# Moving the loads and additions of row tiles 4 to 7, and the order of the last expert block's weight splits

## What was changed

The loads of row tiles 4 to 7, which followed the fourth weight chunk at once, are issued one tile each behind chunks 9, 11, 13 and 15. `add_experts` for them moves from ahead of the gate work into the four attention tiles of the first half. Their four squares on ACT move from ahead of the attention copies to behind the GELU of vg, with Z as scratch, and DVE waits for them ahead of the first convolution; POOL's `row_rstds` moves from ahead of the fifth vg chunk to ahead of the eighth conv0 chunk. In the expert stage the split of the last block's down weights (on ACT and DVE) moves from behind its own hidden transpose to ahead of the copies of the block before it.

```diff
--- before.py
+++ after.py
@@ -358,8 +358,9 @@
                                              ).then_inc(param["spb"], 16)
                                 sp.dma_start(cw[:], w_conv[bass.ds(L, 1)].rearrange("a p f j -> (a p) f j")
                                              ).then_inc(param["conv"], 16)
-                                for j in range(HT_, NT):
-                                    load_rows(j)
+                            late = n - 2 * RAW
+                            if late >= 0 and late % 2 == 0 and late // 2 < HT_:
+                                load_rows(HT_ + late // 2)
 
                     @block.gpsimd
                     def _(pool):
@@ -389,7 +390,7 @@
                                         pattern=[[0, GM_HEADS], [1, P]], channel_multiplier=-1).then_inc(sp_masked, 1)
                         for n in range(SPLIT, HALVES * NCHUNK):
                             half, (name, _, k, _) = n // NCHUNK, chunks[n % NCHUNK]
-                            if (half, name, k) == (0, "vg", 4):
+                            if (half, name, k) == (0, "conv0", 7):
                                 row_rstds(pool, link, slice(HT_, NT), sumsq, rstd_ready)
                             if (name, k) == ("conv0", 4):
                                 pool.wait_ge(head_ms, half + 1)
@@ -672,10 +673,6 @@
                             for i in range(HT_):
                                 tile_done(act, half, "v", i)
                                 tile_out(half, V[:, i, :], "v", i, ACT.Copy)
-                            if half + 1 < HALVES:
-                                for i in range(HT_):
-                                    act.wait_ge(sumsq, (half + 1) * HT_ + i)
-                                    square(half + 1, i, VG[:].rearrange("p i c -> p (i c)"))
 
                             def o_out(i):
                                 act.wait_ge(o_done, half * HT_ + i + 1)
@@ -700,6 +697,10 @@
                             for i in range(HT_):
                                 tile_done(act, half, "vg", i)
                                 tile_out(half, VG[:, i, :], "vg", i, ACT.Gelu_apprx_tanh, slice(0, GM_W))
+                            if half + 1 < HALVES:
+                                for i in range(HT_):
+                                    act.wait_ge(sumsq, (half + 1) * HT_ + i)
+                                    square(half + 1, i, Z[:].rearrange("p f t -> p (f t)"))
 
                             def conv_out(f):
                                 tile_done(act, half, f"conv{f}", 0)
@@ -761,9 +762,6 @@
                         dve.wait_ge(param["gain"], 16)
                         for k in range(KT):
                             hT_low(0, k, k)
-                        if L:
-                            for j in range(HT_, NT):
-                                add_experts(dve, link, YT[j], j, x_loaded[j], added)
                         dve.wait_ge(state_zero, 2)
                         if L == 0:
                             dve.wait_ge(const_ready, 1)
@@ -829,6 +827,8 @@
                                             link(ins)
                                     ins.then_inc(bank_read[6 + c], 1)
                                     mixer_read(dve, half, 6 + c, f"kv{i}")
+                                if L and half == 0:
+                                    add_experts(dve, link, YT[HT_ + i], HT_ + i, x_loaded[HT_ + i], added)
                             head_squares(HT_ - 1)
                             v.tensor_scalar(hs[:], hs[:], 1.0 / DV, EPS, ALU.mult, ALU.add).then_inc(head_ms, 1)
                             link(v.tensor_copy(state[:, 0], state[:, NCH]))
@@ -868,6 +868,7 @@
                                                 ALU.subtract).then_inc(conv_split, 1)
 
                             dve.wait_ge(param["conv"], 16)
+                            dve.wait_ge(sumsq, HALVES * HT_)
                             dve.wait_ge(kd_tr, 2 * half + 2)
                             conv(0)
                             dve.wait_ge(param["gla"], 16)
@@ -1490,13 +1491,17 @@
                                 a(spare[:], ones[:, 0:1], ACT.Silu).then_inc(table_set, 1)
                             act.wait_ge(h_tr, b + 1)
                             a(hbT_hi[:].rearrange("p m c -> p (m c)"), bk_h[:, 0:DX], ACT.Copy).then_inc(hbT_hi_ready, 1)
-                            for u in range(GU_UNITS, UNITS):
-                                high(u, s, i + 1, b + 1)
+                            if next_ahead:
+                                for u in range(GU_UNITS, UNITS):
+                                    high(u, s, i + 1, b + 1)
                             if second_ahead:
                                 for u in range(GU_UNITS):
                                     high(u, s, i + 2, b + 3)
                             if next_ahead:
                                 silu(1 - s, b + 2)
+                            if next_ahead and not second_ahead:
+                                for u in range(GU_UNITS, UNITS):
+                                    high(u, 1 - s, i + 1, b + 2)
                             if second_ahead:
                                 xT_high(b + 3)
                             act.wait_ge(unit_used[UNITS - 1], b + 2)
@@ -1557,8 +1562,9 @@
                             v.tensor_tensor(hbT_lo[:].rearrange("p m c -> p (m c)"), bk_h[:, 0:DX],
                                             hbT_hi[:].rearrange("p m c -> p (m c)").bitcast(F32), ALU.subtract
                                             ).then_inc(hbT_lo_ready, 1)
-                            for u in range(GU_UNITS, UNITS):
-                                low(u, s, b + 1)
+                            if next_ahead:
+                                for u in range(GU_UNITS, UNITS):
+                                    low(u, s, b + 1)
                             dve.wait_ge(yb_free[s], i + 1)
                             v.tensor_copy(idx_out[s][:], slot_row[:, bass.ds(b, 1)]).then_inc(out_set[s], 1)
                             if second_ahead:
@@ -1567,6 +1573,9 @@
                                     low(u, s, b + 3)
                             if next_ahead:
                                 hidden(1 - s, b + 2)
+                            if next_ahead and not second_ahead:
+                                for u in range(GU_UNITS, UNITS):
+                                    low(u, 1 - s, b + 2)
                             if second_ahead:
                                 xT_low(b + 3)
                             dve.wait_ge(unit_used[UNITS - 1], b + 2)
```

## The computation

```python
for l in range(2):
    h = rms_norm(x, attn_norm[l])
    q, k, v, g_out, gk_low, u, vg, x_in, b_gate, c_gate = split(h @ w_in[l])
    o_gla = gla_mixer(q, k, v, g_out, gk_low, w_gk_up[l], b_gk[l], gla_norm[l])   # gated linear attention
    o_gmlp = gmlp_mixer(u, vg, gmlp_norm[l], w_spatial[l], b_spatial[l])
    o_conv = conv_mixer(x_in, b_gate, c_gate, w_conv[l])
    x = x + concat([o_gla, o_gmlp, o_conv]) @ w_out[l]
    h = rms_norm(x, ffn_norm[l])
    x = x + hier_moe(h, ...)      # top-1 of 4 groups, then top-2 of its 8 experts; 32 experts of width 256
out = rms_norm(x, final_norm)
```

## The kernel as it stood

| | |
|---|---|
| median of 3 runs | 1652.49 us (1650.72 to 1653.18) |
| the profiled execution | 1650.34 us, span 1648.5 us |
| busy share PE, DVE, ACT, POOL | 90%, 62%, 53%, 39% |
| mixer of the second layer begins | about 798.5 us |
| one square of a row tile on ACT | 1.06 us, and 0.19 us to read its sum |
| the four squares of tiles 4 to 7, second layer | 882.57 to 887.2 us |
| one w_lo of 384 columns on POOL | 1.0 to 1.3 us |
| the two dn_hi and the two dn_lo of the last block | 2.00 us from 1591.43, 2.36 us from 1592.52 |

### Its profile

How to read it: one execution, slowest core, us unless ns; L and a number is a source line. 1 busy time by engine, 2 the same in 40 slices (tenths; PEclk the granted TensorE clock), 3 DMA queues, 4 the chain that set the end, 5 groups by cost and what they waited for, 6 DMA issues and landing times. The chain is left out here.

```text
span 1648.5 us, 23335 instructions
## 1 busy us (share of the span) xinstructions
PE 1481.6 (90%) x7558; PEld 1187.6 (72%) x7558; DVE 1020.8 (62%) x1444; ACT 881.0 (53%) x1395; POOL 642.7 (39%) x501
## 2 busy tenths in 40 slices
PE   7999999999669999999399999999993999999970
PEld 6877887777358887778387878878761788777750
DVE  2326321361879999999462442224448899999957
ACT  6623444331458788877363343523342788787842
POOL 5536345353323332222274544525522234322313
PEclk9999999999879999999699999999996999999985
DMA  6323233231579999997632232313335999999937
GB/s 210 84 51 93 69 91 90 55 87 58 200 271 354 379 380 373 359 371 272 243 112 68 63 107 73 98 53 76 104 110 187 340 361 364 367 374 378 371 132 307
DMA packets 139760, 335.31 MB, mean 203 GB/s; under 512 B 28176, under 2 KB 61232, under 8 KB 131504
## 3 DMA queue, kind: packets, MB, share of 16 engines
q1 hardware_dynamic: 118960, 294.56, 51.4%
q0 software_dynamic: 19008, 33.60, 5.5%
q10 hardware_dynamic: 1728, 6.29, 1.0%
HBM read 323.88 MB, written 46.14 MB: 224 GB/s over the span
## 5 line engine op out<-in xcount | busy, mean ns | idle before, releaser
L374 POOL TENSOR_TENSOR w_lo<-w_raw,w_hi 128x512 fp32r<-128x512 f32 (+3 forms) x288 | 354.4, 1247 | 389.8 <-ACT w_hi L605 389.8
L1526 DVE TENSOR_TENSOR gu_lo<-R_gu,gu_hi 128x1024 fp32r<-128x1024 f32 x256 | 298.5, 1218 | 18.8 <-ACT gu_hi L1464 18.8
L1464 ACT ACTIVATE gu_hi<-R_gu 128x1024 fp32r<-128x1024 f32 x256 | 253.4, 1054 | 79.6 <-DMA R_gu<-in_w_up_dram 44.0
L605 ACT ACTIVATE w_hi<-w_raw 128x512 fp32r<-128x512 f32 (+3 forms) x288 | 154.9, 559 | 198.7 <-PE bank L586 174.6
L1397 POOL DMA_INDIRECT XB<-h_rows,idx_in x68 | 108.3, 1592 | 286.7 <-PE bank L1585 260.2
L1595 PE MATMUL bank<-gu_hi,xT_hi 128*128 128x512 f32 x512 | 207.8, 406 | 12.1 <-DVE xT_lo L1532 11.8
L1597 PE MATMUL bank<-gu_hi,xT_lo 128*128 128x512 f32 x512 | 201.6, 394 | 0.0
L1596 PE MATMUL bank<-gu_lo,xT_hi 128*128 128x512 f32 x512 | 201.0, 393 | 0.0
L586 PE MATMUL bank<-w_hi,hT_hi 128*128 128x512 f32 (+2 forms) x512 | 179.2, 350 | 2.1 <-DVE hT_lo L752 1.0
L586 PE MATMUL bank<-w_hi,hT_lo 128*128 128x512 f32 (+2 forms) x512 | 173.0, 338 | 0.0
L586 PE MATMUL bank<-w_lo,hT_hi 128*128 128x512 f32 (+2 forms) x512 | 173.0, 338 | 0.0
(11 more groups left out here) (238 smaller groups left out, 2856.8 us busy)
## 6 DMA issues: line engine op xcount, KB each, us to landing
R_gu<-in_w_gate_dram SPq DMA_DIRECT2D x128, 512.0 KB, 6.4
R_gu<-in_w_up_dram SPq DMA_DIRECT2D x128, 512.0 KB, 14.6
R_dn<-in_w_down_dram SPq DMA_DIRECT2D x64, 1024.0 KB, 13.8
w_raw<-in_w_in_dram SPq DMA_DIRECT2D x96, 256.0 KB, 2.7
w_raw<-in_w_out_dram SPq DMA_DIRECT2D x64, 256.0 KB, 2.7
w_raw<-in_w_in_dram SPq DMA_DIRECT2D x64, 192.0 KB, 2.5
YT<-y_rows SPq DMA_DIRECT2D x20, 512.0 KB, 10.7
h_rows<-Hr SPq DMA_DIRECT2D x16, 512.0 KB, 2.8
```

What stands on the lines that cost most here:

```text
L374: g.tensor_tensor(w_lo[:, n % SPLIT, 0:ncols], raw, hi.bitcast(F32), ALU.subtract).then_inc(w_lo_ready, 1)
L605: a(w_hi[:, n % SPLIT, 0:ncols], w_raw[:, n % RAW, 0:ncols], ACT.Copy).then_inc(w_hi_ready, 1)
L1464: a(hi, raw, ACT.Copy).then_inc(unit_hi[u], 1)
L1526: v.tensor_tensor(lo, raw, hi.bitcast(F32), ALU.subtract).then_inc(unit_lo[u], 1)
```

## A guess before measuring

The prediction took TensorE to bound the mixer. From 1652.5 us it added 2.4 for conv0 and 0.2 for the last blocks and subtracted 0.4 for the freed queue: 1654.7 us, range 1650.5 to 1659.0.

## On the chip

Run time stayed within half a per cent, up by 0.33%.

| kernel | median us | ratio to before (95% interval) |
|---|---|---|
| before, 8 runs | 1652.58 | |
| changed, 8 runs | 1657.47 (1656.47 to 1660.16) | 1.0033 (1.0022 to 1.0043) |

By the medians the loss is 4.9 us; the interval of the ratio allows 3.6 to 7.1 us. The profiled executions took 1650.34 and 1657.80 us, 7.5 us apart: more than the medians. Each is one draw from a spread of almost 4 us (1650.72 to 1654.53 before, 1656.47 to 1660.16 after).

The account below looks back on a forecast made before the run.

Parts of the forecast that it names:

- The main cause: Mixer, ACT: four squares of about 1.17 us behind the GELU, named as the risk because they delay the conv0 splits.
- the loss in conv0: Mixer's conv0 on TensorE: late weight chunks, row factors and late loads cost 1.2 us a layer, 2.4 in both.
- the fifth chunk: conv0 weights: split on ACT and POOL by 943.1, wanted by TensorE at 942.9, so 0.2 us lost.
- the seventh: conv0 weights, behind POOL's power for gr: due at 947.1, ready between 946.5 and 948.9, so 0 to 1.8 us lost.
- a share for the row factors: conv0, POOL: the row factors, some 0.9 us on an idle DVE, eat the rest of the slack.
- a late load ahead of the convolution copy: Mixer, ACT: late loads may hold ACT's convolution copy about 0.5 us more.
- Freeing the weight queue: Layer start: moving the row tile loads, and 15.98 us of additions off DVE's way, buys at most 0.2 us a layer.
- The additions fit among the attention tiles: Attention, DVE: it idles over 5 us around most tiles, so the moved additions cost nothing there.
- The last block starts 0.1 us later: Last expert block: early-split dn_lo puts copies and hbT_lo behind it, so down matmuls begin 0.1 us later in each layer.
- The way to 1650.0 us: Faster case: POOL's power shrinks, no conv0 chunk is late, last block's matmuls start 1 us sooner at a higher clock.

## Looking back

### Why the prediction was right, and which term was too small

The forecast was 1654.7 us, in a range of 1650.5 to 1659.0, with no change past 0.2% as the likeliest case. The kernel took 1657.47 us: inside the range, on the slower side as forecast, but beyond 0.2%, which had been given a chance of 0.28. That the number is inside owes something to the width of the range: the largest term had half its size, and one term was missing.

**The main cause, rightly named.** The four squares of row tiles 4 to 7 moved on ACT to a place right behind the GELU, at the moment when the conv0 weight chunks have to be split. With that move (and the row factors that depend on it) made alone on the kernel before, the kernel took 1657.70 us, 1.0025 of before. With everything else of the change kept and only the squares put into ACT's idle time ahead of the attention copies, it took 1654.06 us, 1.0006 with an interval that holds no change, and the stretch from the end of the attention to the first convolution copy fell back from 16.6 to 14.3 us in each layer.

**The term that was too small: the loss in conv0, taken as 1.2 us a layer, is 2.4.** The prediction had the fifth chunk 0.2 us late, the seventh 0 to 1.8 us late, a share for the row factors and 0.5 us for a late load ahead of the convolution copy, and took 1.2 us of all that. The fifth chunk was 0.2 us late, as said. The seventh was 1.5 us late, near the upper end. The lower end needed POOL's power for gr to be shorter than its 3.35 us with DVE less busy. It isn't: DVE was busy for 3.28 us of it before and for 1.98 us in the changed kernel, and it took 3.35 and 3.36 us. Put behind the squares, that power is part of the path. The eighth chunk, behind row factors that took 1.35 us and not the 0.9 of the prediction, was 0.2 us late, and behind each of the three pauses TensorE needed about 0.1 us more to its second matmul. Moving the row factors on to conv1 gave back 0.36 us a layer. The 0.5 us for the late load did not come: ACT was ready for its convolution copy 0.41 us before TensorE was.

**Freeing the weight queue buys at most 0.2 us a layer.** Too low for the second layer, where 0.57 us came back, and too high for the first, where nothing did. A stop that showed as 0.2 us in the matmul's wait had put all of TensorE's later starts 0.57 us back. POOL's w_lo took 2254 ns beside DVE's additions and 1288 ns without them, and the fifth w_lo began 3.1 us earlier with the loads moved; which of the two gave the gain, no run separates.

**The additions fit among the attention tiles.** Right: from the first scores to the end of the attention it was 52.76 us before and 52.73 after.

**The last block starts 0.1 us later.** Right in the mechanism and in size: TensorE stood idle 3.17 us instead of 3.03, and from SiLU to output copy the block took 10.65 us against 10.50 in the changed kernel's profile. With the new order alone the kernel took 0.9998 of before (0.9989 to 1.0007). Other profiles had this block at 9.09 to 11.54 us with the new order and 10.29 to 11.37 with the old, by how long the clock stayed at its half level. The way to 1650.0 us that the prediction named, matmuls that start 1 us sooner and keep a higher clock, did not come: the start was later in every profile, and the clock stayed high in one block of eight.

**The term that was missing: 0.9 us at the end of the kernel.** From DVE's last operation to the end of the span it was 4.8 us before and 5.7 after. All three kernels profiled with the loads and additions moved have the longer end, and none of the three without. Why is open.

**The sum as measured:** 4.76 us lost in conv0 of both layers, 0.57 gained at the second layer's start, 0.30 lost in two last blocks and 0.93 at the end: 4.76 - 0.57 + 0.30 + 0.93 = 5.4 us, beside 4.9 by the medians and 5.5 by the ratio.

With the squares spread, the same terms leave 0.7 us of loss, beside 1.0 by the ratio (from 0.5 faster to 2.3 slower). The timed runs don't resolve it.

### What to carry to other kernels

Work with slack has to be moved within slack: before moving an operation along an in-order engine, look at what follows it at the new place, and at how many buffers ahead the consumer runs there. Here four squares of 1.06 us were free in one stage and cost 2 us of TensorE in another, as a second engine's 3.4 us operation stood behind them in the same chain of splits. The idle time that can take them is seen in the timeline, in the brackets of the rows: 3.2 to 6.0 us ahead of each attention copy.

And before a difference between two orders of the same block is put down to the order, look at every profile that has the block: here one order alone gave 9.09 to 11.54 us.

### What the runs showed of the hardware

- The power on POOL over 16 columns took 2.90 to 2.92 us for hr and 3.35 to 3.37 us for gr in every profile, with DVE busy for 3.28 us of the latter or for 1.98. Short powers did depend on DVE: over 4 columns (row_rstd) 1.01 us with DVE idle and up to 1.39 with DVE busy, over one column 0.55 us with DVE idle and up to 1.60 with DVE busy. Sixteen columns are no small operation.
- A 3.0 to 3.2 us idle of TensorE ahead of the last block's matmuls was followed by the half clock level (0.50 of full) in eleven of twelve blocks, for a length that differed: the same block took 10.29 to 10.66 us, or 11.37 and 11.54 with the longer half level, and 9.09 us in the one block that kept the full clock.
- A w_lo of 512 columns on POOL took 2.25 us beside DVE's three-operand additions and 1.29 us without.
- One stop of TensorE that is 0.2 us long in the view of waits put the starts of all its later matmuls 0.57 us back.
